# Residual x added in every second visit, and the rows loaded from ScalarE's queue

### Which function is being tuned?

```python
x = x + concatenate([ya, yb, yc, yd], axis=-1) @ w_out     # four mixers, then the out projection
h2 = rms(x, ln2)
x = x + (silu(h2 @ w_gate) * (h2 @ w_up)) @ w_down         # D_MODEL = 2048, D_FF = 5632
```

### What does the change do?

x is added in visits 10, 12, 14, 16, 19, 21, 23 and 25 in place of 16 to 23. The first load of x_back is issued in visit 8, and each further one behind the addition that frees the buffer, in that same visit. The loads of the rows (load_pair) go from SyncE's queue to ScalarE's, at points of ScalarE's own program; those of pairs 6 and later are issued behind the first product of the visit in which the slot is free, not at the end of the visit before. What is computed, and all sizes, stay.

```diff
--- before.py
+++ after.py
@@ -185,6 +185,10 @@
     return None
 
 
+
+X_ADDED = (10, 12, 14, 16, 19, 21, 23, 25)
+
+
 def read_of(u, k):
 
 
@@ -570,19 +574,10 @@
                 sp.wait_ge(S["in_lo"], 14 + j + 1)
                 sp.dma_start(glu_dram[j, 1], glu_lo[:, :, :].bitcast(F32)).then_inc(S["glu_spilled"], 16)
 
-            def load_pair(m):
-
-                if m < SLOTS:
-                    sp.wait_ge(S["f_used"], 7 * (UG - 1) + min(2 * m + 1, 7))
-                    sp.wait_ge(S["glu_spilled"], 32 * (m + 1 if m < 4 else UG // 2))
-                else:
-                    sp.wait_ge(S["f_used"], 7 * (UG + FIRST[m - SLOTS] + UD))
-                for i, dst in enumerate((dx_hi, dx_lo)):
-                    sp.dma_start(dst[m % SLOTS][:, :, :].bitcast(F32), glu_dram[m, i]).then_inc(S[f"rows_loaded{m % SLOTS}"], 16)
-
-            def load_x(v):
-                if v > 0:
-                    sp.wait_ge(S["x_made"], 40 + v)
+            def load_x(n):
+                v = X_ADDED[n] % UD
+                if n > 0:
+                    sp.wait_ge(S["x_made"], 40 + n)
                 sp.dma_start(x_back[:, :, :].rearrange("p (k t) n -> p k (t n)", k=2),
                              xT_dram[2 * v:2 * v + 2].rearrange("k p t -> p k t")).then_inc(S["xT_loaded"], 16)
 
@@ -609,23 +604,13 @@
             sp.wait_ge(S["half_used"], 2 * (N1 + N2))
             load_unit(1)
             for u in range(U_ALL):
-                if u == UG - 1:
-                    load_pair(0)
-                    load_pair(1)
                 next_unit(u)
-                if u == UG - 1:
-                    load_pair(2)
-                    load_pair(3)
                 if u < UG and u % 2 == 1:
                     spill_glu(u // 2)
-                if u == UG:
-                    load_pair(4)
-                    load_pair(5)
-                for m in range(SLOTS, UG // 2):
-                    if UG + FIRST[m - SLOTS] + UD - 1 == u:
-                        load_pair(m)
-                if 0 <= u - UG - 2 * UD + 1 < UD:
-                    load_x(u - UG - 2 * UD + 1)
+                if u == UG + UD:
+                    load_x(0)
+                elif u - UG in X_ADDED[:-1]:
+                    load_x(X_ADDED.index(u - UG) + 1)
 
 
         @block.gpsimd
@@ -1502,6 +1487,16 @@
                         copied = fn(dst[:, 1:3, :], psum_two(u, Z), ACT.Copy)
                     own.tell(copied, "banks_copied")
 
+            def load_pair(m):
+
+                if m < SLOTS:
+                    act.wait_ge(S["f_used"], 7 * (UG - 1) + min(2 * m + 1, 7))
+                    act.wait_ge(S["glu_spilled"], 32 * (m + 1 if m < 4 else UG // 2))
+                else:
+                    act.wait_ge(S["f_used"], 7 * (UG + FIRST[m - SLOTS] + UD))
+                for i, dst in enumerate((dx_hi, dx_lo)):
+                    act.dma_start(dst[m % SLOTS][:, :, :].bitcast(F32), glu_dram[m, i]).then_inc(S[f"rows_loaded{m % SLOTS}"], 16)
+
             def out_copy(q, c):
                 i = 5 * q + c
                 t_0, n = CHUNKS[c]
@@ -1543,6 +1538,17 @@
                         first_visit(u, p)
                 if s % 14 == 1 and 0 < s // 14 <= UG // 2:
                     glu_hi_of(s // 14 - 1)
+                u, i = divmod(s, 7)
+                if u == UG - 1 and i in (1, 3, 5):
+                    load_pair(i // 2)
+                elif u == UG and i == 0:
+                    load_pair(3)
+                elif u == UG and i == 5:
+                    load_pair(4)
+                    load_pair(5)
+                for m in range(SLOTS, UG // 2):
+                    if UG + FIRST[m - SLOTS] + UD == u and i == 1:
+                        load_pair(m)
                 if s - 1 in OUT_AT:
                     out_copy(*OUT_AT[s - 1])
 
@@ -2147,17 +2153,16 @@
                 if t == UD and p == 0:
                     dve.wait_ge(S["banks_copied"], UG + 4 * UD)
                     dve.wait_ge(S["u_evac"], 5 * UG + UD)
-                if UD <= t - UD < 2 * UD and p == 2:
-                    v = t - 2 * UD
-                    dve.wait_ge(S["xT_loaded"], 96 + 16 * (v + 1))
+                if t in X_ADDED and p == 2:
+                    dve.wait_ge(S["xT_loaded"], 96 + 16 * (X_ADDED.index(t) + 1))
                     own.tell(tt(s6[:, 0:4, :], s6[:, 0:4, :], x_back[:, :, :], ALU.add), "x_made")
                 if p in (0, 3, 5, 6):
                     dve.wait_ge(S["f_used"], step_of(u, p) + 1)
                     if p == 0:
                         own.tell(tt(s6[:, 4, :], s6[:, 4, :], psum_of(u, X), ALU.add), "u_evac")
                     elif p == 3:
-                        if UD <= t - UD < 2 * UD:
-                            dve.wait_ge(S["x_made"], 40 + t - 2 * UD + 1)
+                        if t in X_ADDED:
+                            dve.wait_ge(S["x_made"], 40 + X_ADDED.index(t) + 1)
                         own.tell(tt(s6[:, 3:6:2, :], s6[:, 3:6:2, :], psum_two(u, Z), ALU.add), "u_evac")
                     elif p == 5:
                         dve.wait_ge(S["u_evac"], read_of(u, 1)[1])
```

### Where does the old version spend its time?

One profiled execution on the slowest core, in us unless ns is written; L12 is line 12 of the kernel. 1 busy time (PEld: TensorE's weight loads), 2 busy tenths in 40 slices (PEclk: granted clock), 3 DMA queues, 4 the chain that ended last, 5 costly groups with the idle time before them and its releaser, 6 DMA issues.

```text
span 2782.2 us, 45260 instructions
## 1 busy us (share of the span) xinstructions
PE 2643.1 (95%) x19211; PEld 2572.8 (92%) x19211; DVE 1700.8 (61%) x2292; ACT 1103.8 (40%) x1521; POOL 378.4 (14%) x175
## 2 busy tenths in 40 slices
PE   5899999999999899959999999999999999988999
PEld 5899999998888899949999999999999999988998
DVE  6745344422122642387877777787877767766787
ACT  4333455443334532243444434444434444332334
POOL 3623223322222343300000000000000000000000
PEclk7999999999999999979999999999999999998999
DMA  6322223232223273224544444454544555455443
GB/s 196 87 66 72 59 71 81 69 81 61 72 60 101 77 198 107 72 65 118 155 121 151 136 136 151 123 159 134 158 123 151 208 190 198 155 199 170 150 164 116
DMA packets 417298, 345.02 MB, mean 124 GB/s; under 512 B 15392, under 2 KB 395532, under 8 KB 416524
## 3 DMA queue, kind: packets, MB, share of 16 engines
q1 hardware_dynamic: 400468, 328.83, 39.4%
q10 hardware_dynamic: 16632, 13.31, 1.5%
HBM read 275.54 MB, written 66.58 MB: 123 GB/s over the span
## 4 chain that ended last, share of the span: by engine, by line
PE 84%; DVE 8%; DMA 4%; ACT 2%; issue 1%; SPq 1%; ACTq 0%; DVEq 0%
PE pair L697 82%; DMA x_back<-xT_spill 2%; DMA f_raw<-in_w_down_dram 2%; DVE scratch L1576 1%; ACT scratch L1090 1%; DVE scratch L1568 1%; ACT L1090 1%; DVE h_lo L1568 1%; DVE f_lo L1568 1%; PE pair L906 1%; DVE xq L1576 0%; DVE gx_lo L1568 0%; PE pair L728 0%; DVE xtok L1576 0%; DVE scratch L1572 0%
## 5 line engine op out<-in xcount | busy, mean ns | idle before, releaser
L697 PE MATMUL pair<-gx_hi,f_hi 128*128 128x288 f32 x2464 | 732.4, 297 | 31.6 <-DVE gx_lo L1568 31.6
L697 PE MATMUL pair<-gx_lo,f_hi 128*128 128x288 f32 x2464 | 729.2, 296 | 0.0
L697 PE MATMUL pair<-gx_hi,f_lo 128*128 128x288 f32 x2464 | 726.7, 295 | 0.0
L1090 ACT ACTIVATE f_hi<-f_raw 128x1024 fp32r<-128x1024 f32 (+5 forms) x328 | 293.2, 894 | 542.8 <-PE pair L697 537.5
L697 PE MATMUL pair<-h_hi,w_hi 128*128 128x288 f32 x2208 | 486.5, 302 | 20.4 <-DVE h_lo L1568 19.7
L697 PEld LDWEIGHTS pair<-gx_hi,f_hi 128*128 128x128 f32 x2464 | 464.1, 188 | 33.1 <-issue 33.1
L697 PE MATMUL pair<-h_lo,w_hi 128*128 128x288 f32 x2208 | 474.9, 297 | 0.0
L697 PE MATMUL pair<-h_hi,w_lo 128*128 128x288 f32 x2208 | 474.7, 297 | 0.0
L697 PEld LDWEIGHTS pair<-gx_hi,f_lo 128*128 128x128 f32 x2464 | 466.4, 189 | 0.0
L697 PEld LDWEIGHTS pair<-gx_lo,f_hi 128*128 128x128 f32 x2464 | 465.0, 189 | 0.0
L645 POOL TENSOR_TENSOR w_lo<-raw,w_hi 128x1024 fp32r<-128x1024 f32 x138 | 344.7, 2501 | 778.2 <-ACT w_hi L1090 777.3
(11 more groups left out here) (206 smaller groups left out, 2562.7 us busy)
## 6 DMA issues: line engine op xcount, KB each, us to landing
raw<-in_w_in_dram SPq DMA_DIRECT2D x52, 1024.0 KB, 5.6
f_raw<-in_w_gate_dram SPq DMA_DIRECT2D x44, 1024.0 KB, 5.8
f_raw<-in_w_up_dram SPq DMA_DIRECT2D x44, 1024.0 KB, 9.0
glu_spill<-glu_hi SPq DMA_DIRECT2D x22, 1008.0 KB, 3.8
glu_spill<-glu_lo SPq DMA_DIRECT2D x22, 1008.0 KB, 3.8
dx_hi<-glu_spill SPq DMA_DIRECT2D x22, 1008.0 KB, 6.5
dx_lo<-glu_spill SPq DMA_DIRECT2D x22, 1008.0 KB, 8.6
f_raw<-in_w_down_dram SPq DMA_DIRECT2D x28, 640.0 KB, 6.3
```

Of the source, the lines that this page charges most:

```text
L697: return nc.tensor.matmul(out, lhsT, rhs, start=start, stop=stop, **kw)
L1090: return nc.scalar.activation(out, in_, f, **kw)
```

### What were the times without the change?

| | |
|---|---|
| median of 3 runs | 2783.1 us (2779.7 to 2786.63) |
| the profiled execution, its time | 2784.09 us |
| its span | 2782.2 us |
| granted TensorE clock, mean | 0.977 |
| TensorE busy (matmul) | 2643.1 us, 95% |
| VectorE busy | 1700.8 us, 61% |
| ScalarE busy | 1103.8 us, 40% |
| DMA, mean over the span | 124 GB/s |
| chain that ended last | TensorE 84%, VectorE 8%, DMA 4% (x_back 2%, w_down 2%) |

### What was expected?

The prediction took TensorE to bound this stage. Up to 35 us won against 6 us of costs gave -29 us, hence 2754 us, with a range of 2744 to 2768 us.

### What happened to the run time?

The edit saved 1.0% of the run time.

| | before | changed |
|---|---|---|
| median | 2781.4 us (4 runs, 2779.46 to 2786.63) | 2753.52 us (4 runs, 2752.09 to 2754.93) |
| ratio | | 0.9897, 95% interval 0.988 to 0.9914 |
| span of the profiled execution | 2782.2 us | 2751.0 us |
| granted TensorE clock, mean | 0.977 | 0.983 |

The kernel became 27.9 us faster by the medians, 31.2 us by the two profiled spans. The two differ since the profiled execution of the kernel before took 2784.09 us, 2.7 us above its median. The forecast was 2754 us.

The account below looks back on a forecast made before the run.

Parts of the forecast that it names:

- The gain, forecast at up to 35 us: From 2454 to 2586 us, where x was added: up to 35 us won, 25 us of idle and 10 us of slower clock.
- No cost for the additions themselves: The additions of x move to other visits and cost nothing more where six pairs are visited.
- the 1 us set aside for a slip: In the denser visits: 1 us of loss allowed for a remaining slip.
- 3 us for ScalarE's wait for the last spill: Start of the down projection: ScalarE waits in its own queue for the last spill before loading pair 4, costing 3 us.
- 2 us for the crowded visits 8 to 10: In 2330 to 2362 us, DMA share 0.87: pairs 6 and 7 issued a product later, first x shares traffic; costs 2 us.
- the total of -29 us: Whole kernel: gain and costs summed as -35 + 6 = -29 us.
- the three small terms: Costs set against the gain: 3 us for the spill wait, 2 us for crowded DMA, 1 us for a slip.
- The way to a slower kernel, late rows: Seven tight visits: rows land late, TensorE waits about 6 us each, 42 us, giving 2796 us; chance of slower 0.03.

### Why the weights of visit 10 come late

The changed kernel issues 4 MB of rows (pairs 6 and 7) in visit 8, then on SyncE's queue the weights of visit 10 and the first x, then 2 MB more of rows (pair 8) in visit 9. Three things differ from before: x is among them, the rows start later, and the rows have a queue of their own.

**first_x_two_visits_later.** x moved out of this stretch:

```diff
--- changed
+++ first_x_two_visits_later
-X_ADDED = (10, 12, 14, 16, 19, 21, 23, 25)
+X_ADDED = (12, 14, 16, 18, 21, 23, 25, 27)
...
-                if u == UG + UD:
+                if u == UG + UD + 2:
                     load_x(0)
```

> The changed kernel with all additions moved (visits 12, 14, 16, 18, 21, 23, 25, 27), so that the first x load starts in visit 10 and not among the loads of visits 8 and 9. In the changed kernel VectorE waits 7.3 us for the weights of visit 10 and TensorE 5.9 us. Theory A, the x load crowds the traffic there: that wait shrinks to the 1.5 us of before and the time falls by 5 us or more, to about 2747 us. Theory B, the rows on a queue of their own no longer stand behind the weights and share the engines with them: the wait stays at 5 us or more, and the time stays within 2 us of the changed kernel.

Measured: 2753.26 us (2751.57 to 2754.59, 4 runs), ratio 0.9899, 0.9883 to 0.9916. VectorE's timeline, with its wait for the weights in brackets:

```profile
2351.13 0.69 DVE L1574 TENSOR_TENSOR s_buf<-f_raw 128x512 f32<-128x512 f32 x1 [7.26 <-DMA f_raw<-in_w_down_dram]
```

The wait is as in the changed kernel (7.27 us). The x load isn't the cause.

**rows_one_product_earlier.** Rows issued as soon as the slot is free:

```diff
--- changed
+++ rows_one_product_earlier
-                    if UG + FIRST[m - SLOTS] + UD == u and i == 1:
+                    if UG + FIRST[m - SLOTS] + UD == u and i == 0:
```

> The changed kernel with the rows of pairs 6 and later issued before the first product of the visit, when the slot has come free, and not behind it. Theory C, the later issue (1.1 us later than before in visit 8) is what makes the weights of visit 10 late: their wait of 7.3 us shrinks by most of itself and the time falls by 4 us or more. Theory B, sharing between the two queues is what makes them late: the rows of visit 9 then also start a product earlier and still land beside the weights, so 5 us or more of the wait stay, and the time is within 2 us of the changed kernel.

Measured: 2755.51 us (2750.53 to 2756.79, 4 runs), ratio 0.9902, 0.9886 to 0.9919. The same place in VectorE's timeline:

```profile
2349.44 0.69 DVE L1574 TENSOR_TENSOR s_buf<-f_raw 128x512 f32<-128x512 f32 x1 [6.33 <-DMA f_raw<-in_w_down_dram]
```

0.9 of 7.3 us went, and the kernel did not become faster than the changed one. The lateness of the rows isn't the main cause either. In this execution the weights of visit 30 took 14.19 us to land (9.34 in the changed kernel), so the start of the rows may shift which weights are hit.

**pair8_four_products_later.** Only the rows that follow the weights are held back:

```diff
--- changed
+++ pair8_four_products_later
-                    if UG + FIRST[m - SLOTS] + UD == u and i == 1:
+                    if UG + FIRST[m - SLOTS] + UD == u and i == (5 if m == 8 else 1):
```

> The changed kernel with the rows of pair 8 alone issued four products later in visit 9 (they are used from visit 11 on), so that they no longer start while the weights of visit 10 are under way; pairs 6 and 7 are as in the changed kernel. Theory B1, rows issued later overtake the weights because they have a queue of their own: VectorE's wait of 7.3 us for the weights shrinks to 1 to 3 us, as before the change, and the time falls by 4 to 6 us, to about 2748 us. Theory B2, the weights are slowed by the 4 MB of pairs 6 and 7, which stand in the other queue and were issued ahead of them: the wait stays at 5 us or more and the time stays within 2 us of the changed kernel.

Measured: 2754.88 us (2754.12 to 2757.7, 4 runs), ratio 0.9909, 0.9893 to 0.9926. Its chain of waits:

```profile
2334.68 9.34 DMA f_raw<-in_w_down_dram
2344.04 0.69 DVE s_buf L1574
...
2347.65 14.77 DMA f_raw<-in_w_down_dram
```

The mechanism is as the first theory said: with pair 8 out of the way the weights of visit 10 land in 9.3 us, and VectorE waits 2.4 us for them. But the time did not fall by 4 to 6 us. The rows of pair 8, issued at 2345.12 us, now meet the weights of visit 11, issued at 2347.24 us, and the rows of pair 9 follow at 2351.22 us, behind these weights, as those of pair 8 did before. The weights take 14.8 us, and VectorE waits 7.0 us there. The loss has moved on by one visit.

The bytes by queue show the overtaking. In the changed kernel the weights were issued at 2334.43 us. From 2334.4 to 2338.9, 2338.9 to 2345 and 2345 to 2349 us the two queues (q1 is SyncE's, q10 ScalarE's) had these packets, MB and shares of the 16 engines:

```profile
q10 hardware_dynamic: 248, 1.84, 97.9%
...
q1 hardware_dynamic: 19, 0.02, 1.2%
...
q1 hardware_dynamic: 1216, 1.46, 72.1%
q10 hardware_dynamic: 114, 0.79, 31.9%
...
q10 hardware_dynamic: 200, 1.40, 83.9%
q1 hardware_dynamic: 81, 0.13, 8.9%
```

First the rows of pairs 6 and 7 fill the engines, as they did before the change. Then the weights flow, beside rows that now come in. In the last 4 us, with weights still to land, the rows of pair 8 move 1.40 MB and SyncE's queue 0.13 MB. On one queue (before) pair 8 stood behind these weights.

### ScalarE's stall in visit 0

**pairs_4_5_five_products_later.** The loads of pairs 4 and 5, which wait for the last spill, moved behind it:

```diff
--- changed
+++ pairs_4_5_five_products_later
-                elif u == UG and i == 5:
+                elif u == UG + 1 and i == 3:
                     load_pair(4)
                     load_pair(5)
```

> The changed kernel with the loads of pairs 4 and 5 moved from product 5 of visit 0 to product 3 of visit 1, where the last spill has landed. ScalarE's stall of 8.3 us in visit 0 goes. Theory 1 of the prediction, the stall costs 3 us: the time falls by about 3 us, to 2750.5 us, and TensorE's waits in 2216 to 2262 us fall from 7.5 to about 4.5 us. Rival, visits 0 and 1 are held by the landing of their weights anyway (the kernel before, without the stall, waits 6.8 us there): the time stays within 1 us of the changed kernel, and TensorE's waits there stay at 6.5 to 7.5 us.

Measured: 2753.72 us (2752.82 to 2754.17, 4 runs), ratio 0.9901, 0.9885 to 0.9918. The stall of 8.3 us is gone, and TensorE's waits in 2216 to 2262 us are:

```profile
PE pair L682 <- DVE f_lo L1574: 7.8, 5, 3.4
PE pair L682 <- ACT acc L1075: 1.0, 1, 1.0
```

8.8 us, a little more than the 7.5 us with the stall, and the time is the same within 0.2 us. The chains of waits show why. In the changed kernel the chain does run through the stall, that is, through ScalarE's row loads and the high part that it makes behind them. Without the stall it runs through the weights of visit 3. The changed kernel first:

```profile
2231.21 0.64 ACTq L1498
2231.96 0.53 ACT f_hi L1075
```

```profile
2237.50 12.16 DMA f_raw<-in_w_down_dram
```

So the stall does hold TensorE up, but where it is taken away the weights hold it up as long, and nothing is won. The edit also moves 4 MB of rows closer to these weights (issued at 2233.91 us and not at 2229.89), and no run tells whether the weights would have landed earlier without that.

### Why the prediction came out, and which of its terms did not

**Main cause.** Before the change the residual x came through a single buffer, loaded at the end of one visit and wanted two products (of seven) into the next, in eight visits in a row. VectorE waited 29.2 us for it and TensorE 31.9 us for VectorE's sums. Starting each load a visit or more ahead removed all of that: with the new visits alone, and the loads of the rows left on SyncE's queue, the kernel took 2745.5 us against 2779.2 us, and no wait for x was left.

**The gain, forecast at up to 35 us: right.** It was split into 25 us of idle and 10 us of slower clock, from 733 matmuls in 132 us against 0.132 us each. Over 1919 matmuls that both kernels share, the stretch went from 291.3 to 254.15 us, 37.2 us less: 25.1 us of idle and 12.1 us of clock. The granted clock there went from 0.95 to 1.00; it had been partly at 1.2 GHz after TensorE's stalls. The Trainium skill (TensorE: Matmul & The Clock Gate, Part 1: The HAM clock gate) describes a clock gate that runs TensorE at 1.2 GHz or at 2.4 GHz. The trace agrees: right behind a wait of 5.9 us in the changed kernel the matmuls start about 0.24 us apart, against 0.132 us at the full clock.

**No cost for the additions themselves: right, and the 1 us set aside for a slip was not needed.** TensorE was busy for 254.15 of 254.15 us, with x added seven times in visits of five and six pairs. The eighth addition, in visit 10 with four pairs, brought no wait for x either.

**3 us for ScalarE's wait for the last spill: too much.** ScalarE's program now waits there until the last rows are in DRAM, before it loads those of pair 4. The stall is there as foreseen, 8.3 us long. But the kernel lost 0.5 us in visits 0 to 8, and with the loads behind the stall moved five products later, so that it was gone, it took 2753.7 us, no less than the 2753.5 us of the change. The step that failed priced the stall by itself. The kernel before already lost nearly as much there by the landing of its weights: from 2216 to 2262 us TensorE waited 6.8 us before the change, 7.5 us after it, and 8.8 us with the stall taken away.

**2 us for the crowded visits 8 to 10: too little, it was 6.8 us, and for another reason.** The prediction named the rows (the other operand of the matmuls, 2 MB for each pair), loaded later, and the traffic of the first x. Moving the first x two visits later left VectorE's 7.3 us wait for the weights of visit 10 at 7.26 us, and issuing the rows a product earlier left it at 6.3 us. What made the weights late was that rows issued after them no longer queue behind them: 14.2 us to land, against 8.4 us before, 7.9 us with the rows back on SyncE's queue, and 9.3 us with the next pair's rows held back by four products. That last kernel gained nothing in all (2754.9 us), since the held-back rows and those of the pair after them then hit the weights of the next visit. Part of the 6.8 us is again clock: the 84 matmuls behind the wait took 13.97 us and not 11.1.

**What the prediction left out.** It gave the whole gain to the lead of a visit. The move of the rows alone, with x in its old visits, brought the kernel to 2759.5 us, 19.6 us less than before, with 7.5 us of waits for x left: SyncE's program no longer waited for the end of the visit ahead of x, and 2 MB of rows no longer stood in front. The trace of the kernel before had shown it: all six waits for x belong to the six loads that stood behind rows. Either half removes most of the same wait, so their gains do not add, and once x is loaded a visit ahead the second half only costs: 8.0 us between the medians of 2745.5 and 2753.5 us, 7.4 us between the profiled spans. The Trainium skill (DMA: Bandwidth & Descriptors, Issuing engines are not separate DMA queues) says that DMAs started by different engines run on the same 16 DMA engines and interleave. The trace agrees: SyncE's and ScalarE's queues moved 1.46 and 0.79 MB side by side in 6.1 us. The same section says that a second issuing engine saves only the time of initiating the transfers. Here the measurements differ: what stands in front of a load in the program and in the queue was worth 19.6 us one way and 8.0 us the other.

So the total of -29 us, against 27.9 us by the medians and 31.2 us by the profiles, is right in its main term. That the three small terms, 6 us in all, came out near the 7.3 us measured (0.5 and 6.8) is luck: two were 3.5 us too much together and the third 4.8 us too little.

**The way to a slower kernel, late rows, did not happen.** In no visit did TensorE wait for rows.

**Still open.** How the DMA engines share their time between two queues in detail was not measured; the bytes by queue show only that rows issued later got most of it at the end. It also stays open why the weights of visit 30 took 9.3 us to land in the changed kernel and 14.2 us with the rows a product earlier: in both, rows were issued behind them, 2.9 and 2.1 us later, so rows behind the weights do not always cost as much as in visit 10.

### What carries over to other kernels?

A load through a single buffer should be moved in the program to where its landing time fits between the release of the buffer and the next use; here 21 to 37 us lay between the issue of a load and its use, against landings of 8.5 to 15.1 us. When one queue holds both urgent and patient loads, its order decides who comes late: before the change the rows stood ahead of x, which VectorE waited for, but behind the weights of visit 10, which landed in 8.4 us. Moving the patient loads to a second queue frees the issuing program, but lets them overtake, so try each half of such a change alone. Before pricing a stall of a helper engine, look at what would end last in that stretch without it: the stall can be on the chain of waits and still cost nothing, if another wait ends just behind it.

### What did the runs show of the hardware?

In the crowded stretch the core's 16 DMA engines moved 369 to 417 GB/s, and there the order decided who came late: the 1 MB of weights of visit 10 took 7.9 to 8.4 us to land in a common queue and 13.3 to 14.7 us beside a second queue that was filled behind them. In the kernel before, from visit 11 to visit 28, TensorE's stalls of at most 7 us each cost half as much again in slower clock, 12.1 us on top of 25.1 us idle, so here a short stall that returned in each visit was dearer than its idle time.
